# Block 0's row work spread over selection and heads, with 13 slots and the distance mask added on TensorE

## What was changed

Block 0's u rows are no longer done by quarters on VectorE: `go_on` does single rows, one after each of the 16 selection rounds of a block, two per attention head, one per product of the branches and of the output. The search for a head's experts is cut into seven parts that go with single rows. The ring has 13 slots. The index scores of block 3 go head by head beside the attention heads of block 2; the selections of blocks 1 and 2 both stand ahead of the heads of block 1. The index projections stand behind block 0's numbers, and ten of the remaining gate products between the index scores of blocks 1 and 2. TensorE adds distance and mask to the attention scores by a second product (a diagonal matrix of the slope, times the distance tile), where VectorE did it before; ScalarE takes the exponential from PSUM. The weights of the small products have three lanes for four.

```diff
-    RING0 = 10
+    RING0 = 13
...
-    TOPK_HOOK = {b: [4 + 6 * (b - 1) + n for n in range(4)] for b in LATER}
-    HEAD_HOOK = {b: {2: 8 + 6 * (b - 1), 5: 9 + 6 * (b - 1)} for b in LATER}
-    YA_HOOK, YB_HOOK = {3: 22, 7: 23}, {3: 24, 7: 25}
-    OUT_HOOK = [26, 27, 28, 29]
-    QUERY_HOOK = list(range(30, QUARTERS0 + ADD_LAG))
+    INDEX_BESIDE = {2: 3}
+    beside("first", "qqqq" + "g" * 10)      # g: a gate product, q: a quarter of TensorE and ScalarE
+    beside("second", "qgqgqq")
+    for b in (1, 2):
+        for h in (1, 3, 5, 7):
+            beside(("head", b, h), "q")
+    for n in range(4):
+        beside(("select", n), "gq")
+    for h in (1, 3, 5, 7):
+        beside(("head", 3, h), "q")
+    for j in (3, 7):
+        beside(("ya", j), "q")
+    for j in (3, 7):
+        beside(("yb", j), "q")
+    for n in range(4):
+        beside(("out", n), "q")
+    for j in (0, 1, 2, 4, 6, 8, 10):
+        beside(("query", j), "q")
...
 # TensorE
             def att_scores(b, h):
-                done(product(("S", b, h), [(q, kT[g * HD:(g + 1) * HD, 0:(b + 1) * P])], (b + 1) * P))
+                nc.tensor.matmul(ps[:, 0:W], q, kT[g * HD:(g + 1) * HD, 0:W], start=True, stop=False)
...
+                done(nc.tensor.matmul(ps[:, 0:W], slopes[:, h, :], dm[b], start=False, stop=True))
...
-            for key in BESIDE[0]:
-                beside_one(key)
-            for b in LATER:
-                for h in range(IH):
...
-                for quarter, key in enumerate(BESIDE[b]):
-                    beside_one(key)
-                    hook(TOPK_HOOK[b][quarter])
-                heads(b)
+            for j in range(4):
+                index_in(j)
+            fill_read(pe, ("idx_in", 3))
+            for h in range(IH):
+                index_scores(1, h)
+            beside("first")
+            for h in range(IH):
+                index_scores(2, h)
+            beside("second")
+            heads(1)
+            heads(2)
+            for n in range(4):
+                beside(("select", n))
+            heads(3)
...
 # VectorE
             def masked_scores(b, h):
...
-                take(V.scalar_tensor_tensor(out=z, in0=dm[:, 0:W], scalar=2.0 ** (-8.0 * (h + 1) / AH),
-                                            in1=ps[:, 0:W], op0=ALU.mult, op1=ALU.add))
-                fill_read(dve, ("S", b, h))
-                V.tensor_reduce(st[:, 16 + n:17 + n], z, AX.X, ALU.max, negate=True).then_inc(z_ready, 1)
+                V.tensor_reduce(st[:, 16 + n:17 + n], ready(("S", b, h))[:, 0:(b + 1) * P], AX.X, ALU.max,
+                                negate=True).then_inc(top_ready, 1)
...
             def heads(b):
                 masked_scores(b, 0)
                 for h in range(AH):
                     if h + 1 < AH:
                         masked_scores(b, h + 1)
-                    if b and h in HEAD_HOOK[b]:
-                        hook(HEAD_HOOK[b][h])
+                    if b in INDEX_BESIDE:
+                        add_index(INDEX_BESIDE[b], h)
+                    if b:
+                        go_on(2)
                     if h:
                         head_out(b, h - 1, AH * b + h - 1)
...
+            def select(b, r0, r1):
...
+                for r in range(r0, r1):
+                    src = scores[b] if r == 0 else wk[:, 0:W]
+                    step(V.max(selw[:, 0:8], src))
+                    step(V.match_replace(wk[:, 0:W], selw[:, 0:8], src, TAKEN))
+                    go_on(1)
...
+            def go_on(rows):
+                for _ in range(rows):
+                    unit, part, n = row_now[0] // PK, row_now[0] % PK // 4, row_now[0] % 4
+                    row_now[0] += 1
+                    dot0(unit, 4 * part + n)
+                    if part == 1 and n == 0 and unit:
+                        weights0(unit - 1)
+                    if part == 1 and 1 <= unit < PH - 1:
+                        find0(unit + 1, n)
+                    if part == 2 and 1 <= unit < PH - 1 and n < 3:
+                        find0(unit + 1, 4 + n)
+                    if part == 3 and n == 0 and 1 <= unit < PH - 1:
+                        weigh0(unit + 1)
+            def dot0(head, k):
+                number = FIRST_ROWS.index(("u", head, k))
+                dve.wait_ge(row0_in[number % RING0], 16 * (number // RING0 + 1))
+                if k == 0 and head >= 2:
+                    dve.wait_ge(gelu0_ready, head - 1)
+                V.tensor_tensor_reduce(row0(number), row0(number), h2_0, 1.0, 0.0,
+                                       ALU.mult, ALU.add, products0[head % 2][:, k:k + 1]).then_inc(u0_used, 1)
...
             for head in range(2):
-                find0(head)
+                for part in range(7):
+                    find0(head, part)
                 weigh0(head)
-            for q in range(4):
-                hook(q)
...
+            for b in (1, 2):
                 for h in range(IH):
...
+                    add_index(b, h)
+                select(b, 0, TOPK // 8)
+            heads(1)
+            heads(2)
+            select(3, 0, TOPK // 8)
+            heads(3)
...
             for j in range(KD):
...
-                if j in YA_HOOK:
-                    hook(YA_HOOK[j])
+                go_on(1)
...
-            for q in OUT_HOOK[3:] + QUERY_HOOK[0:3]:
-                hook(q)
+            go_on(4)
+            weights0(PH - 1)
```

More of the change, by code:

```diff
@@ L103, in hybrid_hgrn2_dsa_peer_kernel, with beside @@
     FIRST_GATES = {1: ("ga0", 0), 3: ("ga0", 1), 5: ("gb0", 0), 7: ("gb0", 1)}
[L104 to L108, removed]
+    INDEX_BESIDE = {2: 3}
     QUARTERS0 = 4 * PH
     V_LAG, ADD_LAG = 6, 7
-    TOPK_HOOK = {b: [4 + 6 * (b - 1) + n for n in range(4)] for b in LATER}
-    HEAD_HOOK = {b: {2: 8 + 6 * (b - 1), 5: 9 + 6 * (b - 1)} for b in LATER}
-    YA_HOOK, YB_HOOK = {3: 22, 7: 23}, {3: 24, 7: 25}
-    OUT_HOOK = [26, 27, 28, 29]
-    QUERY_HOOK = list(range(30, QUARTERS0 + ADD_LAG))
+    gates_left = [("ga", j) for j in range(KD)] + [("gb", j) for j in range(KD)]
+    quarters_left = list(range(QUARTERS0 + ADD_LAG))
+    BESIDE = {}
+    def beside(place, what):
+        BESIDE[place] = [("gate", gates_left.pop(0)) if c == "g" else ("quarter", quarters_left.pop(0)) for c in what]
+    beside("first", "qqqq" + "g" * 10)
[15 more added lines that the diff above has]
+        beside(("query", j), "q")
+    assert not gates_left and not quarters_left
     def plan_turn(h):
@@ L123, in plan_hook @@
         unit, part = q // 4, q % 4
-        if part == 1 and 1 <= unit <= PH:
+        if part == 2 and 1 <= unit <= PH:
             plan(("spread", unit - 1), "A")
@@ L127, in plan_hook, with plan_beside @@
             plan(("turn", unit + 1), "A")
+    def plan_beside(place):
+        for kind, what in BESIDE.get(place, ()):
+            if kind == "gate":
+                plan(what, "A")
+            else:
+                plan_hook(what)
     def plan_heads(b):
-        plan(("S", b, 0), "V")
+        plan(("S", b, 0), "A")
         for h in range(AH):
             if h + 1 < AH:
-                plan(("S", b, h + 1), "V")
+                plan(("S", b, h + 1), "A")
             plan(("pT", b, h), "A")
@@ L152, in hybrid_hgrn2_dsa_peer_kernel @@
         plan(("out0", h), "V")
-    for j in range(2):
-        plan(("idx_in", j), "A")
+    plan(("idx_in", 4), "A")
     for h in range(2):
@@ L161, in hybrid_hgrn2_dsa_peer_kernel @@
         plan(("sc0", i), "A")
-    for j in range(2, 5):
-        plan(("idx_in", j), "A")
     plan_turn(0)
     plan_turn(1)
-    for key in BESIDE[0]:
-        plan(key, "A")
-    for b in LATER:
-        for h in range(IH):
-            plan(("I", b, h), "A")
-        for quarter, key in enumerate(BESIDE[b]):
-            plan(key, "A")
-            plan_hook(TOPK_HOOK[b][quarter])
-        plan_heads(b)
+    for j in range(4):
+        plan(("idx_in", j), "A")
+    for h in range(IH):
+        plan(("I", 1, h), "A")
+    plan_beside("first")
+    for h in range(IH):
+        plan(("I", 2, h), "A")
+    plan_beside("second")
+    plan_heads(1)
+    plan_heads(2)
+    for n in range(4):
+        plan_beside(("select", n))
+    plan_heads(3)
     for j in range(KD):
         plan(("ya_wa", j), "V")
-        if j in YA_HOOK:
-            plan_hook(YA_HOOK[j])
+        plan_beside(("ya", j))
     for b in LATER:
@@ L366, in hybrid_hgrn2_dsa_peer_kernel @@
         w_loaded = [sem(f"w_loaded{s}") for s in range(NW)]
-        small_loaded = [sem(f"small_loaded{s}") for s in range(4)]
+        small_loaded = [sem(f"small_loaded{s}") for s in range(3)]
         ada_in = [sem(f"ada_in{s}") for s in range(2)]
@@ L569, in _ @@
                 if i == 2:
-                    sp.wait_ge(filled, fills[("mT", 1)] + 1)
+                    sp.wait_ge(filled, fills[("ya0", 1)] + 1)
                 small_used(sp, i)
@@ L633, in gather_u0 @@
                     number = FIRST_ROWS.index(("u", head, k))
+                    if number == 10:
```

(112 more changed lines are left out.)

219 lines of the change are left out of this document (97 added, 122 removed).

## The computation

```python
# attention branch, blocks of 128 queries
s = einsum('bqhd,bsd->bqhs', qib, k_idx)                       # 8 index heads
I = where(causal, einsum('bqh,bqhs->bqs', wb, relu(s)) * idx_scale, -inf)
_, sel = top_k(I, 128)
sc = einsum('bqgrd,bqkgd->bqgrk', qg, kg) * att_scale
sc = sc - slopes * dist                                        # ALiBi
p = softmax(where(valid, sc, -inf)); o = einsum('bqgrk,bqkgd->bqgrd', p, vg)
# merged = sigmoid(ga)*(A @ w_a) + sigmoid(gb)*(B @ w_b); x += gate1 * (merged @ w_out)
# channel part, for each token and each of 8 heads
s1, i1 = top_k(sc[:, :, 0], 16); s2, i2 = top_k(sc[:, :, 1], 16)
cand = s1[..., :, None] + s2[..., None, :]                     # 16 x 16
top_s, pos = top_k(cand, 16); eidx = take_along_axis(cidx, pos)
a = gelu(einsum('td,thkd->thk', xb, u[eb]))
y = einsum('thk,thkd->td', softmax(top_s) * a, vtab[eb]);  x += gate2 * y
```

## The kernel as it stood

| what | value |
|---|---|
| median of three runs | 1916.83 us (1916.79 to 1924.36) |
| the profiled execution: time, span | 1920.7 us, 1919.0 us |
| granted TensorE clock, mean | 0.919 |
| TensorE / VectorE / ScalarE / GpSimd busy | 79% / 67% / 22% / 40% |
| HBM read | 634.06 MB, 332 GB/s over the span |

### Its profile

The page is one execution under the profiler, slowest core; times in us unless marked ns, Lnnn a source line. Parts: engine busy times, 40 slices in busy tenths (PEclk is TensorE's granted clock), DMA queues, the critical chain, the costliest instruction groups (busy, mean ns, idle before and its releaser), DMA issues.

```text
span 1919.0 us, 15334 instructions
## 1 busy us (share of the span) xinstructions
PE 1511.0 (79%) x4716; PEld 741.2 (39%) x4716; DVE 1277.1 (67%) x3113; ACT 425.3 (22%) x1045; POOL 765.0 (40%) x721
## 2 busy tenths in 40 slices
PE   5999889994638469988969777777877768777777
PEld 2544644852314145754624322222322223323332
DVE  5556322678777965844585777777777778777754
ACT  2214422122112031021132222222222222222211
POOL 0000000354455635744575444444544444444541
PEclk8999989996767769989979999989999998999999
DMA  9842235786576857989899999999999999999995
GB/s 360 304 163 86 88 110 205 276 316 229 209 310 222 329 195 313 399 317 344 312 402 420 421 421 422 420 423 421 422 421 421 422 420 411 415 422 421 414 418 239
DMA packets 121908, 637.19 MB, mean 332 GB/s; under 512 B 15457, under 2 KB 15585, under 8 KB 72161
## 3 DMA queue, kind: packets, MB, share of 16 engines
q0 software_dynamic: 96768, 536.91, 69.6%
q1 hardware_dynamic: 25058, 99.29, 13.7%
HBM read 634.06 MB, written 2.10 MB: 332 GB/s over the span
## 4 chain that ended last, share of the span: by engine, by line
PE 41%; DMA 34%; DVE 15%; issue 4%; POOL 4%; ACT 2%; SPq 1%; DVEq 0%; ACTq 0%; POOLq 0%
PE PS L1040 21%; DMA WR<-in_peer_uv,idx_now 17%; PE PS L1331 12%; DMA MODS<-in_peer_uv,idx_now 9%; DMA FQ<-in_peer_uv,idx_now 4%; DVE WR L1816 2%; PE PS L1161 2%; PE PS L1295 2%; DMA WR<-in_peer_u,AI 2%; POOL WR L672 1%; PE PS L1046 1%; POOL WR L650 1%; DVE VG L1722 1%; DVE selw L1721 1%; POOL WR L636 1%
## 5 line engine op out<-in xcount | busy, mean ns | idle before, releaser
L1331 PE MATMUL PS<-WR,SM 128*128 128x512 f32 x1056 | 497.0, 620 | 147.5 <-ACT SM L993 147.5
L1816 DVE CUSTOM_DVE_ANT_0 WR<-WR,HT 128x1024 f32<-128x1024 f32 x264 | 321.3, 1225 | 164.7 <-DMA WR<-in_peer_uv,idx_now 133.7
L672 POOL DMA_INDIRECT WR<-in_peer_uv,idx_now x232 | 266.2, 1147 | 300.9 <-PE PS L1331 284.5
L1331 PEld LDWEIGHTS PS<-WR,SM 128*128 128x128 f32 x1056 | 200.0, 196 | 442.4 <-issue 236.4
L636 POOL DMA_INDIRECT WR<-in_peer_u,AI x128 | 143.6, 1122 | 205.7 <-DVE onorm L1601 122.3
L650 POOL DMA_INDIRECT WR<-in_peer_v,idx_now x128 | 136.7, 1068 | 180.7 <-PE PS L1161 147.0
L1016 ACT ACTIVATE aw<-aw 128x2 f32<-128x2 f32 x177 | 36.0, 203 | 689.3 <-DVE aw L1816 689.3
L1040 PE MATMUL PS<-HT,WR 128*128 128x384 f32 (+1 forms) x448 | 162.0, 520 | 0.1
L1331 PE MATMUL PS<-FQ,SM 128*128 128x512 f32 x240 | 115.2, 625 | 33.0 <-ACT SM L993 33.0
L993 ACT ACTIVATE SM<-ident,aw 128x128 f32<-128x128 f32 x384 | 130.0, 386 | 32.7 <-DVE aw L1822 19.6
L1040 PE MATMUL PS<-WR,HT 128*128 128x512 f32 (+1 forms) x320 | 128.7, 562 | 0.0
(11 more groups left out here) (307 smaller groups left out, 2070.7 us busy)
## 6 DMA issues: line engine op xcount, KB each, us to landing
WR<-in_w_packed SPq DMA_DIRECT2D x30, 1024.0 KB, 7.6
WR<-in_w_in SPq DMA_DIRECT2D x4, 4096.0 KB, 13.8
XR<-in_w_ada SPq DMA_DIRECT2D x16, 1024.0 KB, 5.3
WR<-in_w_ada SPq DMA_DIRECT2D x4, 2048.0 KB, 13.2
WR<-in_w_out SPq DMA_DIRECT2D x1, 4096.0 KB, 13.1
WR<-in_peer_uv,idx_now POOLq DMA_INDIRECT x232, 18.6
WR<-in_w_in SPq DMA_DIRECT2D x1, 3072.0 KB, 12.6
WR<-in_peer_v,idx_now POOLq DMA_INDIRECT x160, 7.3
```

The lines of the kernel that those rows point to most:

```text
L672: pool.indirect_dma_start(at, None, table[0], bass.IndirectOffsetOnAxis(ap=index, axis=0)).then_inc(arrived, 16)
L1331: last = nc.tensor.matmul(sums_of(head // PH)[:, h, :], diag[:, k, :], v[:, 512 * h:512 * h + 512], start=head % PH == 0 and k == 0, stop= ...
L1816: V.tensor_tensor_reduce(u, u, h2[:, head // PH, :], 1.0, 0.0, ALU.mult, ALU.add, products[:, k:k + 1]).then_inc(u_used, 1)
```

## On the chip

The kernel needs nearly the same time, 0.5% more.

The changed kernel takes 1927.93 us (median of 20 runs, 1921.52 to 1937.52) against 1917.99 us of the kernel before, run beside it: ratio 1.005, 95% interval 1.0037 to 1.0062. It is half a per cent slower. The profiled execution took 1935.18 us, with a span of 1933.4 us, 7 us above the median of these runs, so the difference of the two profiled spans (14.4 us) is larger than that of the medians (9.9 us).

A forecast was written before the change was run, and what follows sets the result against it. Between about 400 and 715 us neither transfers nor TensorE fill the span, so the middle stage's end decides; later TensorE, then DMA. Terms -13 + 10 + 10 - 17 - 15 - 6 = -31 us, 14 us taken back: 1899 us, range 1872 to 1926.

The forecast's parts named there:

- took back 14 us: Middle stage: 14 us returned for VectorE waiting on block 2's index scores and heads waiting on TensorE's additions of unlanded rows.
- the place where the time is decided: The change pays by how much sooner the middle stage ends; what follows should only slide.
- Taking distance and mask off VectorE: Attention heads of three blocks: the addition from PSUM goes from VectorE, estimated by width at 13 us.
- TensorE's second product stands mostly where TensorE waits anyway: Attention heads: TensorE's second product per head falls mostly in time where it waits; no cost was entered in the sum.
- The waits for gathered rows: 34.8 us of waits for gathered rows, which 13 slots and single rows should halve: -17 us.
- The eight rows fewer behind the last normalization: Behind the last normalization: eight rows fewer stand there, -6 us of 10.
- The waits for TensorE in the heads: Attention heads: about 20 us of VectorE's waits for TensorE, now filled by rows, -15 us.
- The start of block 1's selection: Block 1's selection begins near 397 us instead of 407, with 16 rows undone: net a loss of 10 us.
- the 20 us of rows not yet done: At block 1's selection start, 16 rows are still undone and now stand inside the selection: 20 us.
- The forecast's route to a slower kernel: In-order TensorE holds scores back behind row additions, two microseconds for each of 20 quarters: 1940 us; slower had chance 0.15.

## Review

### Why the prediction was wrong

The kernel became 10 us slower (1927.93 against 1917.99 us), where 1899 us was forecast, faster by 1%. The main cause is an idle time of VectorE that the change itself puts in. Ten gate products (the projections that give the branches' gates), 51.84 us of TensorE, stand between the index scores of block 1 and those of block 2. VectorE is through with block 1's selection at 435 us and waits 14.7 us for the first score. With seven gate products there instead of ten the wait was gone and the kernel took 1912.99 us, 15 us less, ratio to the kernel before 0.997 for 1.005.

That wait was in the forecast, which took back 14 us for it together with the waits for late rows, and the place where the time is decided was right as well: the changed kernel is 10.0 us behind when VectorE ends block 3's heads (727.7 against 717.7 us), and this slides to the end. The forecast fell by the gains that were set against it:

- **Taking distance and mask off VectorE, put at -13 us, gave 1.7 us by the medians, which is inside the intervals.** The step that failed is the assumption that TensorE's second product stands mostly where TensorE waits anyway. With the addition back on VectorE the kernel took 1929.67 us: in the attention heads of blocks 1 to 3 VectorE then had 14.7 us more to do and TensorE 20.8 us less, and the three stages together took 156.1 us for 155.2. In block 3's heads of the changed kernel TensorE is busy for 44.5 us of 48.2. The reading is that score, maximum, exponential, transposition and product form one chain through three engines, and that work passed from one of them to another stays on it. The move did something ahead of the stage: the search for block 0's experts begins at 346.0 us with the addition on TensorE and at 352.5 us with it on VectorE. From the search to the end of the heads, the stage that the forecast priced, the changed kernel is 3.5 us the longer one.
- **The waits for gathered rows, put at -17 us, gave 5.5 us.** The 34.8 us taken from the trace were those of the whole span. Only 13.3 us of them stood before the end of block 3's heads; the longest, 16.6 us up to 858.78 us, stood behind the last normalization, where TensorE was busy for 15.7 of these 16.6 us. In the changed kernel 7.8 us are left before the heads end, and behind them, up to the last normalization, 19.0 us stand where 3.6 us stood. Those cost little: that stretch takes 113.0 us for 112.0. The number was right and its stretch was not read. The longest wait of the kernel before:

```profile
858.78 1.23 DVE L1634 CUSTOM_DVE_ANT_0 XR<-WR,MODS 128x1024 f32<-128x1024 f32 x1 [16.61 <-DMA WR<-in_peer_u,AI]
```

- **The eight rows fewer behind the last normalization, put at -6 us, gave 2 us at most.** From the last normalization to the gathers of the next part it is 94.2 us before (829.54 to 923.71) and 92.1 us after (840.66 to 932.77). From 831 to 923 us of the kernel before TensorE is busy for 83.6 of 92 us, and in the changed kernel for 89.6 of the 91 us from 841 on: it has more left to do there, and VectorE's rows are not what fills the time.
- **The waits for TensorE in the heads, put at -15 us, gave 7.7 us** (26.8 to 19.1 us), and a new wait took more than that: block 3's index scores, now one for each head of block 2, came late by 13.6 us in all, where the kernel before waited 2.3 us for them. The forecast did not price it.
- **The start of block 1's selection was foreseen to 1.5 us** (397 forecast, 395.6 measured), with the 20 us of rows not yet done. Part of this is luck: the search ahead of it began 5 us sooner than before (346.0 for 351.0 us), which the forecast did not count, and from there the sums were 3.6 us later than forecast. In this time lie 25 us in which VectorE does nothing, as the four index projections stand behind the numbers of block 0's second head on TensorE. The forecast took them as given. Moving two of the projections ahead (with seven gates) started the sums 8.6 us sooner and took 1907.75 us, 5 us less than seven gates alone.

The sum of what the two traces show closes: from the search for block 0's experts to VectorE's last instruction for the heads, the stage starts 5.0 us sooner, VectorE works 5.5 us less and idles 20.5 us more, of which the waits for index scores alone are +37.5 us (15.8 to 53.3) and the others together negative; in all +10.0 us at the heads' end.

The forecast's route to a slower kernel was TensorE held up behind additions of rows not yet landed, 1940 us. That is not what happened: in this stage TensorE waited 12.2 us for v rows, 16.9 us in the kernel before. With ten slots under the new order this wait was 25.8 us, VectorE's waits for u rows rose from 7.8 to 32.8 us, and the kernel took 1954.4 us. The three more slots thus pay for a need that the new order creates (16 rows in each block's heads where there were eight) more than for the old waits.

The mechanism behind the main cause is order: in the programs of TensorE and ScalarE the gate products stand ahead of block 2's index scores, and neither engine passed over them. The Trainium skill, in Perfetto Trace Analysis, section Tensor Engine Instruction, says that ScalarE, VectorE and GpSimd are strict FIFOs and that TensorE can only pull weight loads ahead. The trace agrees: the index scores began at 448.33 us, right as the 160 pieces ended, though their inputs had been ready since before 396 us, as block 1's scores from the same four projections ended then.

What stays open: how much of the 25 us before block 1's sums could come back, since the one move that removed most of them kept only about 5 us, within overlapping intervals; why the search begins some 6 us sooner with the addition on TensorE; where block 3's index scores would wait less than the 13.6 us; and whether single rows between the selection rounds are worth anything by themselves. For the last three no run was made.

### What to carry to other kernels

Price a wait by the stretch in which it stands: take the total of a view only after cutting it at the point where another engine takes over. When independent filler work is put ahead of what the limiting engine needs next, fit its length to the time that engine is busy anyway (here 36 us of gates beside 39 us of VectorE's work left no wait, and 52 us cost 15). Moving work from one engine to another gained next to nothing here, where both are links of one chain, however idle the receiver looks on the whole page.

### What the runs showed of the hardware

TensorE's granted clock differs between executions in stages where it waits often, and the time differs with it. These are the heads of blocks 1 and 2 in five profiles, in which the two stages have the same work (339 or 340 pieces on TensorE, 78.4 to 79.3 us busy on VectorE):

| what the kernel does otherwise ahead of the two stages (its median) | granted clock in each | TensorE busy | length |
|---|---|---|---|
| seven gate products for ten, all four index projections moved ahead of the numbers (1913.38 us) | 0.77, 0.84 | 79.0 us | 100.4 us |
| seven gate products for ten (1912.99 us) | 0.74, 0.81 | 81.0 us | 103.4 us |
| nothing: the changed kernel (1927.93 us) | 0.66, 0.74 | 88.0 us | 107.0 us |
| seven gate products for ten, two of the projections moved further ahead (1907.75 us) | 0.66, 0.70 | 90.5 us | 109.9 us |
| the four index projections ahead of the numbers (1924.97 us) | 0.66, 0.70 | 91.2 us | 110.2 us |

Between 780 and 820 us, where the engine had no gap, it was 1.00. Whether the lower clock lengthens the stage, or longer waits lower the clock, these profiles do not tell apart. A granted clock between one half and full is a mean over stretches at 1.2 and at 2.4 GHz: the Trainium skill, TensorE: Matmul & The Clock Gate, section Part 1, states that in the kernels measured there the clock stood at one of these two levels only. The means here fit that, as none of them lies under one half, but they do not show it. Over the 20 executions of the changed kernel the mean clock ran from 0.918 to 0.933, and the five fastest (1921.52 to 1925.63 us) had 0.925 to 0.933, the five slowest (1930.68 to 1937.52 us) 0.918 to 0.926.
